# Mixer from its second pass and gates: upper weights times both parts of the activation as one product of 512 columns, sums added behind PSUM

**Profile.** One profiled execution on the slowest core, in us unless ns is written; L12 is line 12 of the kernel. 1 busy time (PEld: TensorE's weight loads), 2 busy tenths in 40 slices (PEclk: granted clock), 3 DMA queues, 4 the chain that ended last, 5 costly groups with the idle time before them and its releaser, 6 DMA issues.

```text
span 1037.0 us, 18893 instructions
## 1 busy us (share of the span) xinstructions
PE 1012.3 (98%) x7284; PEld 945.4 (91%) x7284; DVE 752.8 (73%) x1007; ACT 591.9 (57%) x833; POOL 7.3 (1%) x20
## 2 busy tenths in 40 slices
PE   7999999999999999999999999999999989999997
PEld 6999999999999999877899999999989978888886
DVE  6676655457766566777878877777866478888886
ACT  7554565555544344567866655554637466566664
POOL 0000000000000000000000000000020000000000
PEclk9999999999999999999999999999999999999999
DMA  8635656546665654553554766664434374666662
GB/s 296 207 118 179 206 180 208 180 162 198 205 192 181 208 192 163 167 197 123 163 163 128 226 193 184 182 182 120 132 70 122 113 203 143 185 189 193 192 172 81
DMA packets 191264, 178.86 MB, mean 172 GB/s; under 512 B 17444, under 2 KB 169586, under 8 KB 191218
## 3 DMA queue, kind: packets, MB, share of 16 engines
q1 hardware_dynamic: 191218, 178.22, 55.5%
HBM read 177.15 MB, written 1.05 MB: 172 GB/s over the span
## 4 chain that ended last, share of the span: by engine, by line
PE 80%; DVE 8%; ACT 6%; DMA 4%; issue 2%; SPq 0%; ACTq 0%; DVEq 0%
PE psum L618 14%; PE psum L620 14%; PE psum L619 14%; PE psum L820 13%; PE psum L822 7%; PE psum L625 4%; PE psum L627 4%; PE psum L626 4%; DVE whl L1728 3%; ACT whl L1239 3%; DMA raw<-w_in 2%; DMA raw<-da_w_qkv 1%; PE psum L968 1%; PE psum L952 1%; PE psum L967 1%
## 5 line engine op out<-in xcount | busy, mean ns | idle before, releaser
L1728 DVE TENSOR_TENSOR whl<-raw,whl 128x2048 fp32r<-128x2048 f32 (+2 forms) x145 | 296.1, 2048 | 98.0 <-ACT whl L1239 97.6
L1239 ACT ACTIVATE whl<-raw 128x2048 fp32r<-128x2048 f32 (+2 forms) x145 | 248.3, 1717 | 76.5 <-DMA raw<-w_in 33.4
L618 PE MATMUL psum<-hT,whl 128*128 128x256 f32 (+1 forms) x784 | 220.2, 281 | 2.8 <-DVE whl L1728 1.4
L620 PE MATMUL psum<-hT,whl 128*128 128x256 f32 (+1 forms) x784 | 219.1, 279 | 0.0
L619 PE MATMUL psum<-hT,whl 128*128 128x256 f32 (+1 forms) x784 | 218.9, 279 | 0.0
L820 PE MATMUL psum<-hT,whl 128*128 128x512 f32 x608 | 214.3, 393 | 3.5 <-DVE hT L1803 3.5
L822 PE MATMUL psum<-hT,whl 128*128 128x256 f32 x608 | 171.9, 283 | 0.0
L618 PEld LDWEIGHTS psum<-hT,whl 128*128 128x128 f32 (+1 forms) x784 | 147.1, 188 | 3.8 <-DVE whl L1728 1.6
L619 PEld LDWEIGHTS psum<-hT,whl 128*128 128x128 f32 (+1 forms) x784 | 147.1, 188 | 0.1
L620 PEld LDWEIGHTS psum<-hT,whl 128*128 128x128 f32 (+1 forms) x784 | 147.1, 188 | 0.0
L618 PE MATMUL psum<-lat,whl 128*128 128x256 f32 (+1 forms) x512 | 143.9, 281 | 0.0
(11 more groups left out here) (254 smaller groups left out, 1628.4 us busy)
## 6 DMA issues: line engine op xcount, KB each, us to landing
raw<-w_ff SPq DMA_DIRECT2D x32, 1024.0 KB, 5.7
raw<-w_in SPq DMA_DIRECT2D x24, 1024.0 KB, 5.2
raw<-ffn_w_up SPq DMA_DIRECT2D x44, 512.0 KB, 5.0
q_sb<-ffn_w_up SPq DMA_DIRECT2D x44, 512.0 KB, 5.1
raw<-da_w_qkv SPq DMA_DIRECT2D x12, 1024.0 KB, 5.0
q_sb<-ffn_w_down SPq DMA_DIRECT2D x22, 512.0 KB, 3.8
raw<-ffn_w_down SPq DMA_DIRECT2D x22, 512.0 KB, 3.8
raw<-w_proj_a SPq DMA_DIRECT2D x4, 1024.0 KB, 5.1
```

The costliest lines, as they stand in the source:

```text
L618: mm(dst, weight(n, 0, cols, kt, c0, m), hi, start=start, stop=False, skip_group_check=True)
L620: return mm(dst, weight(n, 1, cols, kt, c0, m), hi, start=False, stop=stop, skip_group_check=True)
L1239: fn(whl[:, slot, 0, 0:w], landing(n)[:, 0:w], ACT.Copy).then_inc(hi_ready, 1)
L1728: tt(whl[:, slot, 1, 0:w], landing(n)[:, 0:w], whl[:, slot, 0, 0:w].bitcast(F32), ALU.subtract).then_inc(lo_ready, 1)
```

**Starting point.**

| | before |
|---|---|
| median of 3 runs | 1037.47 us (1036.34 to 1039.14) |
| profiled execution, its own time | 1038.75 us |
| span of its trace | 1037.0 us |
| granted TensorE clock, mean | 0.997 |
| PE busy | 1012.3 us (98%) |
| PEld busy | 945.4 us (91%) |
| DVE busy | 752.8 us (73%) |
| ACT busy | 591.9 us (57%) |
| DMA, mean | 172 GB/s |

**Reference program.**

```python
proj = jnp.einsum('bsd,dc->bsc', h, w_in[l])
u, v, bg, cg, xs, ga, gb = jnp.split(proj, split_at, axis=-1)
ga = ga + b_gate[l, :D_MODEL]
gb = gb + b_gate[l, D_MODEL:]
u = jax.nn.gelu(u, approximate=False)
v = rmsnorm(jax.nn.gelu(v, approximate=False), norm_v_g[l])
a = spatial_gating(u, v, w_s[l], b_s[l])
c = bg * causal_dwconv(cg * xs, conv_w[l])
m = (jax.nn.sigmoid(ga) * jnp.einsum('bsc,cd->bsd', a, w_proj_a[l])
     + jax.nn.sigmoid(gb) * jnp.einsum('bsc,cd->bsd', c, w_proj_b[l]))
x = x + jnp.einsum('bsd,de->bse', m, w_out[l])
```

**Change tried.** From the mixer's second pass, and in all gate passes, one matmul multiplies the upper weights by both parts of the activation at once (512 columns), and one of 256 columns adds the lower weights times the upper part. The two halves of the sum then lie in two PSUM banks. ScalarE copies one half to SBUF, VectorE adds the other to it, and everything that read the bank before (the products, the Gelu, the Sigmoid) now reads the sum from SBUF. The waits that keep order are renewed to suit.

```diff
--- before.py
+++ after.py
@@ -328,6 +328,7 @@
         up_sums = [psum[:, 0:2], psum[:, 4:6]]
         bank = [psum[:, 2], psum[:, 3], psum[:, 6], psum[:, 7]]
         py, px = psum[:, 4], psum[:, 5]
+        sums = [psum[:, 2:4], psum[:, 6:8], psum[:, 0:2], psum[:, 4:6]]
         pxs = psum[:, 5:7].rearrange("p c a b -> p c (a b)")


@@ -362,6 +363,8 @@
         a_f, a_hi, a_ready = sem("a_f"), sem("a_hi"), sem("a_ready")
         c_hi, c_ready = sem("c_hi"), sem("c_ready")
         m_f, m_hi, m_ready = sem("m_f"), sem("m_hi"), sem("m_ready")
+        gate_low, gate_sum, proj_sum = sem("gate_low"), sem("gate_sum"), sem("proj_sum")
+        mix_low, xs_sum, bg_sum, u_sum = [sem(k) for k in ("mix_low", "xs_sum", "bg_sum", "u_sum")]
         ffs = [{k: sem(f"{k}{l}") for k in ("up_read", "low", "scaled", "conv_b", "conv_g", "silu", "z_f", "z_hi", "z_ready", "sum_done",
                                      "x_done")}
                for l in range(3)]
@@ -649,6 +652,21 @@
                 if half in (None, 1):
                     last.then_inc(chunk_used, 1)

+            def project_wide(s, n, src, i):
+
+
+                pe.wait_ge(lo_ready, i * RING + (n + 1))
+                pe.wait_ge(bank_free[s], i + uses(n))
+                for other in ((1,), (2, 3), (), ())[s]:
+                    pe.wait_ge(bank_free[other], i + uses(n - s + other))
+                for j in range(2):
+                    for kt in range(KT):
+                        mm(sums[s][:, j], weight(n, 0, PAIR, kt, j * P, P), src[:, kt], start=kt == 0, stop=False,
+                           skip_group_check=True)
+                        last = mm(sums[s][:, j, 0, :], weight(n, 1, PAIR, kt, j * P, P), src[:, kt, 0, :], start=False,
+                                  stop=kt == KT - 1, skip_group_check=True)
+                last.then_inc(chunk_used, 1)
+
             def project_tokens(n, src, first=None, half=None):

                 b = take(n) if half in (None, 0) and n >= N_MIX else bank[bank_of(n)]
@@ -778,15 +796,18 @@
                         last.then_inc(mix_done, 1)

             mixer(0, spatial=True)
+
+            pe.wait_ge(mix_read, A_GROUPS)
             with pe.Fori(1, 4) as i:
-                mixer(i)
+                for s in range(4):
+                    project_wide(s, N_MIX + s, hT, i)
             with pe.Fori(0, 4) as i:
-                project(N_GATE, hT, i)
+                project_wide(0, N_GATE, hT, i)
                 pe.wait_ge(a_ready, 4)
-                project(N_GATE + 1, aT, i)
-                project(N_GATE + 2, hT, i)
+                project_wide(1, N_GATE + 1, aT, i)
+                project_wide(2, N_GATE + 2, hT, i)
                 pe.wait_ge(c_ready, 4)
-                project(N_GATE + 3, cT, i)
+                project_wide(3, N_GATE + 3, cT, i)

             def m_pair(kt):
                 if kt % 2 == 0:
@@ -1358,16 +1379,40 @@
             act.wait_ge(lam_sum, 1)
             fn(lam[:, 2:4], lam[:, 0:2], ACT.Exp).then_inc(lam_exp, 1)
             with act.Fori(1, 4) as i:
-                mixer(i)
+                n = N_MIX
+                split_hi(n + LEAD, i)
+                free_wait(n, i)
+                act.wait_ge(bank_free[2], i + uses(n + 2))
+                fn(t_act[:, 1, :, :], sums[0][:, :, 1, :], ACT.Copy).then_inc(mix_low, 1)
+                split_hi(n + 1 + LEAD, i)
+                free_wait(n + 1, i)
+                fn(conv_in[:, 0, :, 2:], sums[1][:, :, 1, :], ACT.Copy).then_inc(mix_low, 1)
+                split_hi(n + 2 + LEAD, i)
+                free_wait(n + 2, i)
+                act.wait_ge(c_ready, i)
+                fn(t_dve[:, 1, :, :], sums[2][:, :, 1, :], ACT.Copy).then_inc(mix_low, 1)
+                act.wait_ge(bank_free[2], i + (uses(n + 2) + 1))
+                fn(cT[:, bass.ds(i * 2, 2), 0, :], t_dve[:, 1, :, :], ACT.Copy).then_inc(c_hi, 1)
+                split_hi(n + 3 + LEAD, i)
+                free_wait(n + 3, i)
+                act.wait_ge(a_f, i)
+                fn(t_act[:, 0, :, :], sums[3][:, :, 1, :], ACT.Copy).then_inc(mix_low, 1)
+                act.wait_ge(u_sum, i)
+                fn(t_act[:, 0, :, :], t_act[:, 0, :, :], ACT.Gelu).then_inc(bank_free[3], 1)
+                act.wait_ge(a_f, i + 1)
+                fn(aT[:, bass.ds(i * 2, 2), 0, :], t_dve[:, 0, :, :], ACT.Copy).then_inc(a_hi, 1)

             with act.Fori(0, 4) as i:
                 for s in range(4):
                     n = N_GATE + s
                     split_hi(n + LEAD, i)
+                    free_wait(n, i)
+                    to = t_act if s % 2 == 0 else conv_out
+                    fn(to[:, s // 2, :, :], sums[s][:, :, 1, :], ACT.Copy).then_inc(gate_low, 1)
                     if s % 2 == 0:
-                        free_wait(n, i)
+                        act.wait_ge(gate_sum, i * 2 + (s // 2 + 1))
                         for b in range(2):
-                            ins = fn(t_act[:, s // 2, b, :], bank[s][:, b, :], ACT.Sigmoid,
+                            ins = fn(t_act[:, s // 2, b, :], t_act[:, s // 2, b, :], ACT.Sigmoid,
                                      bias=vcol[:, bass.ds(i * 2 + (COL["b_gate"] + KT * (s // 2) + b), 1)])
                         ins.then_inc(bank_free[s], 1)
                 act.wait_ge(m_f, i + 1)
@@ -1934,7 +1979,37 @@
             mixer(0, spatial=True)
             with dve.Fori(1, 4) as i:
                 step.enter(i - 1, 6)
-                mixer(i)
+                n = N_MIX
+                split_lo(n + LEAD, i)
+                dve.wait_ge(mix_low, i * 4 - 3)
+                tt(t_act[:, 1, :, :], sums[0][:, :, 0, :], t_act[:, 1, :, :], ALU.add).then_inc(bank_free[0], 1)
+                split_lo(n + 1 + LEAD, i)
+                dve.wait_ge(mix_low, i * 4 - 2)
+                tt(conv_in[:, 0, :, 2:], sums[1][:, :, 0, :], conv_in[:, 0, :, 2:], ALU.add).then_inc(xs_sum, 1)
+                dve.wait_ge(xs_sum, i)
+                dve.wait_ge(bank_free[0], i + (uses(n) + 1))
+                tt(conv_in[:, 0, :, 2:], conv_in[:, 0, :, 2:], t_act[:, 1, :, :], ALU.mult).then_inc(bank_free[1], 1)
+                dve.wait_ge(bank_free[1], i + (uses(n + 1) + 1))
+                for b in range(2):
+                    col = lambda tap: vcol[:, bass.ds(i * 2 + (COL["conv_w"] + KT * tap + b), 1)]
+                    step.wait(step.mark(convolve(0, b, col)))
+                split_lo(n + 2 + LEAD, i)
+                dve.wait_ge(mix_low, i * 4 - 1)
+                tt(t_dve[:, 1, :, :], sums[2][:, :, 0, :], t_dve[:, 1, :, :], ALU.add).then_inc(bg_sum, 1)
+                dve.wait_ge(bg_sum, i)
+                tt(t_dve[:, 1, :, :], conv_out[:, 0, :, :], t_dve[:, 1, :, :], ALU.mult).then_inc(bank_free[2], 1)
+                split_lo(n + 3 + LEAD, i)
+                dve.wait_ge(c_hi, i + 1)
+                dve.wait_ge(bank_free[2], i + (uses(n + 2) + 1))
+                tt(cT[:, bass.ds(i * 2, 2), 1, :], t_dve[:, 1, :, :], cT[:, bass.ds(i * 2, 2), 0, :].bitcast(F32),
+                   ALU.subtract).then_inc(c_ready, 1)
+                dve.wait_ge(mix_low, i * 4)
+                tt(t_act[:, 0, :, :], sums[3][:, :, 0, :], t_act[:, 0, :, :], ALU.add).then_inc(u_sum, 1)
+                dve.wait_ge(bank_free[3], i + (uses(n + 3) + 1))
+                tt(t_dve[:, 0, :, :], t_act[:, 0, :, :], mixed[:, bass.ds(i * 2, 2), :], ALU.mult).then_inc(a_f, 1)
+                dve.wait_ge(a_hi, i + 1)
+                tt(aT[:, bass.ds(i * 2, 2), 1, :], t_dve[:, 0, :, :], aT[:, bass.ds(i * 2, 2), 0, :].bitcast(F32),
+                   ALU.subtract).then_inc(a_ready, 1)
             step.leave(3)
             dve.wait_ge(lam_exp, 1)
             step.wait(step.mark(tt(lam[:, 4:5], lam[:, 3:4], lam[:, 2:3], ALU.subtract)))
@@ -1944,10 +2019,14 @@
                 n = N_GATE
                 for s in range(4):
                     split_lo(n + s + LEAD, i)
+                    dve.wait_ge(gate_low, i * 4 + (s + 1))
+                    to = t_act if s % 2 == 0 else conv_out
+                    tt(to[:, s // 2, :, :], sums[s][:, :, 0, :], to[:, s // 2, :, :],
+                       ALU.add).then_inc(gate_sum if s % 2 == 0 else proj_sum, 1)
                     if s % 2 == 1:
-                        chunk_wait(n + s, i)
+                        dve.wait_ge(proj_sum, i * 2 + (s // 2 + 1))
                         dve.wait_ge(bank_free[s - 1], i + (uses(n + s - 1) + 1))
-                        tt(conv_out[:, s // 2, :, :], bank[s][:], t_act[:, s // 2, :, :],
+                        tt(conv_out[:, s // 2, :, :], conv_out[:, s // 2, :, :], t_act[:, s // 2, :, :],
                            ALU.mult).then_inc(bank_free[s], 1)
                         dve.wait_ge(bank_free[s], i + (uses(n + s) + 1))
                 tt(t_dve[:, 0, :, :], conv_out[:, 0, :, :], conv_out[:, 1, :, :], ALU.add).then_inc(m_f, 1)
```

**Predicted.** The prediction took the mixer's almost slackless loop through ScalarE's and VectorE's queues to bound the kernel. Mixer 7.5 us minus gates 1.0 us gave 6.5 us slower, 1044 us, range 1037 to 1050.

**Outcome.** Change in run time: +2.1%.

The kernel became slower: 1059.49 us (median of 5 runs, 1058.83 to 1059.87) against 1037.98 us before (1036.34 to 1039.59). The ratio is 1.0207, with a 95% interval of 1.0194 to 1.0221. The profiled execution took 1058.83 us, its span is 1057.0 us.

What follows compares the result with a forecast made beforehand.

Steps and rivals of the forecast that it cites:

- a mixer loop of 25.5 us: Mixer, queues of ScalarE and VectorE: sums and Gelu add 3.3 us, about 3.7 us with waits, partly absorbed by 0.83 us.
- the last part of a ready 7.5 us later: Mixer's end, before the gates' projection of a: 1.5 us shows first, then 3 us, and 3 us for the tail.
- the gates have fewer serial steps and stay near TensorE's pace: Gates: should stay near TensorE's pace, gaining about 1 us or losing some by the same cause; counted as 1.0 us gained.
- The gain: TensorE's chunks in mixer and gates: 16 fewer matmuls each, 28 x 0.06 = 1.7 us saved, perhaps 2.5 us.
- The forecast's other side: Mixer loop stays under TensorE's pace, copies and sums fall into existing weight waits, shorter products give 1035 us; faster 0.08.

**Why the prediction was wrong.**

**The main cause of the measured outcome.** The kernel lost 21.5 us because the copies and sums that the wide product needs behind PSUM lengthened a serial loop through the queues of ScalarE and VectorE, in the gates as well as in the mixer. Each engine runs its program in order, and ScalarE's rounding of the coming weights (the first half of a split) stood behind elementwise work that now waits for the other engine. The loop rose from 22.55 to 25.41 us a pass in the mixer, and in the gates to 25.03 us where TensorE's four chunks need about 22.2 us. TensorE waited 8.3 us for weights that were not yet split, 5.8 us of it in the gates, where ScalarE waited for no transfer (147 to 245 us): the weights were there in raw form. Two runs show it from both sides: with three narrow products put back and the copies and sums behind PSUM kept, the kernel took 1058.86 us, as slow as with the wide product; with all instructions kept and ScalarE's splits moved ahead of the work that waits for VectorE, it took 1036.96 us, a ratio of 0.9983 (0.9971 to 0.9995) to the kernel before.

**The direction and the mechanism in the mixer were right.** The forecast was slower, by a mixer loop of 25.5 us instead of 22.55 us, from four sums of 0.68 us and a Gelu that now stands between a sum and a product. It measured 25.41 us. The forecast had the last part of a ready 7.5 us later (1.5 us for the first lengthened pass, 3 us for the second, 3 us for the tail); it was 6.5 us (0.6, 2.9 and 3.0 us).

**The size was wrong, by the gates.** The forecast was 1044 us with a range up to 1050; 1059.49 us was measured. The step that failed was the sentence that the gates have fewer serial steps and stay near TensorE's pace, gaining about 1 us or losing some by the same cause. They lost 11.7 us, and the product behind them, for which the sum had no term, 1.8 us. With the mixer's 6.5 us that is the 20.0 us of the traces. The loop had been added up for the mixer from rows, and for the gates it had only been judged by the number of steps. Added up from the trace of the kernel after, one gate pass holds four splits by VectorE of 2.29 us, three roundings by ScalarE of 1.9 us that VectorE waits for, four sums of 0.68 us, two pairs of Sigmoids of 0.91 us a pair, two products and one more sum of 0.69 us, a rounding of m of 0.63 us, and two table loads of 1.28 us: 24.7 us, and with the steps between engines the 25.03 us. One of the table loads is new on the chain: the Sigmoid's table load ran from 175.61 us, after the sum that the Sigmoid waits for had ended at 175.50 us. Before the change the Sigmoid read PSUM and waited for no work of VectorE. ScalarE stood idle 2.56 us in front of that load, with a split queued behind it. When the gates were left as they had been and only the mixer changed, they ran at 22.62 us a pass and the kernel took 1046.13 us; when the gates kept the change and two splits stood ahead of the Sigmoids, they ran at 22.19 us and the kernel took 1046.35 us. So the gates, with the product behind them, were worth 13 to 14 us, and the order of the work in ScalarE's queue decided it.

The Trainium skill, "TensorE: Matmul & The Clock Gate", in the table at its head, calls the queues of ScalarE and VectorE strictly first in, first out. The traces agree: the waits of 4.16 us of VectorE for a rounding vanished when that rounding was put earlier in ScalarE's queue.

**A term that was missing: TensorE's clock after a wait.** The sum had no such term. After the wait of 3.28 us for the last part of m, TensorE ran at half its clock for part of the next chunk (the steps between matmuls were 0.21 instead of 0.118 us), and from the last part of m to the second sum into x it took 10.64 us, against 8.87 us before: the 1.8 us above. With three narrow products put back, the profiled execution shows no such fall after a like wait (3.13 us), and the same stretch took 8.11 us. So the fall cost about 2.5 us where it came, an estimate from these two traces. It follows the stalls and does not cause them: by the end of the gates 18.2 us had already been lost. The execution without it took 1056.32 us, the fastest of its four (the others 1057.55 to 1060.46 us).

**The gain was small, as forecast, but its size was read in another stage.** The wide form saves nothing in streamed columns. The forecast took 0.06 us a chunk from the feed-forward stage, 1.7 us in all, perhaps 2.5 us. In the gates, where TensorE waited for nothing, a chunk took 5.65 us before and 5.55 us in the wide form, 0.10 us; if the mixer's chunks gain the same, that is 28 x 0.10 = 2.8 us, an estimate. Three narrow products into the two banks took 5.60 us, so about half of it does not need the wide product; why is open. With the splits moved the kernel ended 1.5 us under the kernel before, by medians. Whether that is the product or the new order of the splits was not separated.

**The rivals.** That the wide product costs time on TensorE is ruled out by the run with three narrow products in its place (1058.86 us). That run keeps the pairs of banks; these are ruled out as the cause by the run that only moved ScalarE's splits and kept the pairs (1036.96 us). TensorE had waited 2.8 us for the bank pair which the Gelu releases late, and that wait vanished there too. The forecast's other side, that the copies and sums fall into waits that are there anyway and the kernel takes 1035 us, did not come with the order as changed; with the three splits moved the kernel came near it.

**What to carry to other kernels.**

Before work is moved from TensorE to the engines behind PSUM, add up the loop from one split of weights to the next through both queues, for every stage that the change touches, and compare it with TensorE's time for the same chunks; ScalarE's and VectorE's busy shares of 57% and 73% said nothing of it. An instruction that another engine's next product waits for belongs ahead of one that itself waits for that engine: here three splits moved in ScalarE's program turned a ratio of 1.0207 into 0.9983. And where a product streams the same columns in fewer instructions, take its gain from the step between starts, in the stage that is changed: here it was 0.10 us in a chunk of 5.65 us (0.06 us had been read in another stage), against one more copy and one more sum behind PSUM for each chunk.

**What the runs showed of the hardware that was not expected.**

After waits of 3.28 us (for m) and 4.06 us (for a) in the kernel after, TensorE's clock stood at its lower level for a while once work was taken up again, and so it did after 3.89 us in the run with the change in the mixer alone. In that run, stretches in us, their length, busy times of PE, PEld, DVE, ACT and POOL, then the granted clock:

```profile
145.00:147.00 2.00, 1.68 (x11) 1.71 (x12) 0.30 (x3) 1.99 (x2) 0.00 (x0) 0.77 0.08 25
147.00:149.00 2.00, 2.00 (x11) 2.00 (x11) 1.49 (x1) 1.97 (x3) 0.00 (x0) 0.50 0.00 0
...
151.00:153.00 2.00, 2.00 (x19) 2.00 (x18) 1.54 (x1) 0.43 (x1) 0.00 (x0) 1.00 0.96 297
```

The first six matmuls after the wait still ran at about the full step (0.12 us, the first 0.20 us); then the granted clock was 0.50, that is 1.2 of 2.4 GHz, and by 151 us it was back at 1.00. After a wait of 1.36 us at the same place, with the splits moved in mixer and gates, it did not fall; the mean granted clock of that trace is 1.0. The length of the wait alone does not decide it: with three narrow products put back the clock stayed at 1.00 after a wait of 3.13 us for m, and one wait of 3.5 us late in the program, the same in all six kernels, was followed by a fall in three traces (in that of the kernel before 0.50 from 846 to 848 us) and by none in the three others (with all splits moved 1.00 from 840 to 850 us). So what the clock takes can differ between executions of the same work. The Trainium skill, "TensorE: Matmul & The Clock Gate", "What's actually happening", has the lower level as the state at rest, which activity releases. The traces agree as far as each fall shown here follows idle time and ends under load, but not every wait of that length brought one.

The table load of 1.28 us is what the Trainium skill, "ScalarE: Activation LUTs", "What ACT_TABLE_LOAD costs", measures (about 1283 ns). The Trainium skill adds there a drain of about 1380 ns for every switch to a different set of tables. Here the Sigmoid started at 176.91 us, 0.02 us after the load had ended, and the load at 194.39 us started 0.02 us after the rounding of m had ended (193.74 + 0.63 us), so no such time shows behind a load or ahead of it.
